# A chunked delta rule: outputs, scan steps and copies in another order, and one subtraction per scan step

## What was changed

- The new values of both directions lie in one slot per scan step: direction 0 uses one half of the partitions, direction 1 the other. `vnew` is indexed by the step's parity and half its number instead of by direction. Both products of `scan_ws` go to one bank, and one subtraction of 128 partitions a step takes the place of two of 64.
- The copies of `u` into `vnew` move from ScalarE to VectorE, after both directions' products.
- The state outputs are cut in two, before and after the update of level 3; the chunk outputs are cut in two around the update of level 4. The row sums go from level 1 to level 2 and into another bank, the next keys' transposes from level 3 to level 4, the differences one level later.
- In the first half of the scan the preparations of the next unit stand at other places; the turned scaled queries go to banks 4 and 5, so that the wait for their copies goes from the first `y` to the first turn of the inverse.
- The scaled values (`make_vb`) of a unit are made in its own first level and no longer before it.

The core of the diff:

```diff
+        def row(d, c):
+            i = chunks(d).index(c)
+            return i % 2, i // 2
...
                 def qe_turn(n, d):
-                    pe.wait_ge(chn_sb, 2 * n + 1 + d)
                     pe.wait_ge(qe_done, 2 * n + d + 1)
-                    turn(d, qe[d], qeT_ps)
+                    pe.wait_ge(x_done[1], n + 1)
+                    turn(4 + d, qe[d], qeT_ps)
...
                     if lv == 0:
                         pe.wait_ge(xturn_sb, n + 1)
-                        pe.wait_ge(qeT_sb, 2 * n + 2)
+                        pe.wait_ge(chn_sb, 2 * n + 2)
...
                     for lv in range(LV):
                         y(n, lv)
                         inv_turn(n, lv)
-                        if n >= 1 and lv == LV - 1:
-                            out_chunks(n - 1)
-                        if n >= 1 and SPLIT + lv < NCHUNK:
-                            scan_ws(n - 1, SPLIT + lv)
+                        if n >= 1:
+                            if SPLIT + lv < NCHUNK:
+                                scan_ws(n - 1, SPLIT + lv)
+                            if lv == 3:
+                                out_states(n - 1, (1, 2), True)
+                            if lv == 4:
+                                out_chunks(n - 1, (1, 2))
                         if lv == 0:
                             gram(n, 1)
                         upd(n, lv)
-                        if n >= 1 and SPLIT + lv < NC1:
-                            scan_kv(n - 1, SPLIT + lv)
+                        if n >= 1:
+                            if SPLIT + lv < NC1:
+                                scan_kv(n - 1, SPLIT + lv)
+                            if lv == 3:
+                                out_states(n - 1, (0, 3), False)
+                            if lv == 4:
+                                out_chunks(n - 1, (0, 3)).then_inc(o_ps, 1)
                         if lv == 1:
                             qk_turn(n)
-                            if more:
-                                rows(n + 1)
-                        if lv == 3:
-                            if n >= 1:
-                                out_states(n - 1)
-                            if more:
-                                tok_k(n + 1)
+                        if lv == 2 and more:
+                            rows(n + 1)
+                        if lv == 4 and more:
+                            tok_k(n + 1)
                     make_u(n)
                     make_w(n)
                     scan_kv(n, 0)
                     if more:
                         channels(n + 1, 0)
+                    scan_ws(n, 1)
+                    if more:
+                        gram(n + 1, 0)
+                    scan_kv(n, 1)
+                    if more:
+                        tok_q(n + 1)
                     if n >= 1:
                         out_turn(n - 1)
+                    scan_ws(n, 2)
                     if more:
-                        tok_q(n + 1)
-                    for i in range(1, SPLIT):
-                        scan_ws(n, i)
-                        if more:
-                            if i == 1:
-                                gram(n + 1, 0)
-                            if i == 3:
-                                x_turn(n + 1)
-                        scan_kv(n, i)
-                        if more:
-                            if i == 1:
-                                channels(n + 1, 1)
-                                tok_v(n + 1)
-                            if i == 3:
-                                qe_turn(n + 1, 0)
-                                qe_turn(n + 1, 1)
+                        channels(n + 1, 1)
+                    scan_kv(n, 2)
+                    scan_ws(n, 3)
+                    if more:
+                        x_turn(n + 1)
+                    scan_kv(n, 3)
+                    if more:
+                        qe_turn(n + 1, 0)
+                        qe_turn(n + 1, 1)
+                        tok_v(n + 1)
...
-                    for d in range(2):
-                        act.wait_ge(u_ps[d], n + 1)
-                        act.activation(vnew[d][:, :, :], ps[:, d, :], ACT.Copy).then_inc(u_sb[d], 1)
...
                 def scan_vnew(n, i):
-                    for d in range(2):
-                        t, half = place(chunks(d)[i])
-                        dve.wait_ge(ws_ps[d], n * NC1 + i)
-                        dve.tensor_tensor(vnew[d][half, t, :], vnew[d][half, t, :], ps[half, 6 + d, 0:P],
-                                          ALU.subtract).then_inc(vnew_done[d], 1)
+                    dve.wait_ge(ws_ps, n * NC1 + i)
+                    dve.tensor_tensor(vnew[i % 2][:, i // 2, :], vnew[i % 2][:, i // 2, :], ps[:, 6, 0:P],
+                                      ALU.subtract).then_inc(vnew_done, 1)
...
-                        if lv == 3 and more:
+                        if lv == 4 and more:
                             differences(n + 1, 1)
                         inverse(n, lv)
...
-                        if lv == 2 and more:
+                        if lv == 3 and more:
                             differences(n + 1, 0)
                     if more:
                         make_kn(n + 1)
+                    for d in range(2):
+                        dve.wait_ge(u_ps, n + 1)
+                        if n >= 1:
+                            dve.wait_ge(o_ps, n)
+                        dve.tensor_copy(vnew[d][:, :, :].rearrange("p t c -> p (t c)"), ps[:, d, :]).then_inc(u_sb[d], 1)
                     if n >= 1:
                         mean_square(n - 1)
                     scan_state(n, 0)
                     if n >= 1:
                         normed_out(n - 1)
+                    scan_vnew(n, 1)
+                    scan_state(n, 1)
                     if more:
                         make_qn(n + 1)
-                    for i in range(1, SPLIT):
-                        scan_vnew(n, i)
-                        scan_state(n, i)
-                        if i == 1 and n >= 1:
-                            gated_out(n - 1)
-                        if i < 3 and more:
-                            make_x(n + 1, i - 1)
+                        make_x(n + 1, 0)
+                    scan_vnew(n, 2)
+                    if more:
+                        make_x(n + 1, 1)
+                    scan_state(n, 2)
+                    if n >= 1:
+                        gated_out(n - 1)
+                    scan_vnew(n, 3)
+                    scan_state(n, 3)
```

More of the change, by code:

```diff
@@ L997, in phase_deltanet @@
         invT_sb = sem("invT_sb")
-        u_ps = [sem(f"u_ps{d}") for d in range(2)]
+        u_ps = sem("u_ps")
         u_sb = [sem(f"u_sb{d}") for d in range(2)]
@@ L1001, in phase_deltanet @@
         w_sb = sem("w_sb")
-        ws_ps = [sem(f"ws_ps{d}") for d in range(2)]
-        vnew_done = [sem(f"vnew_done{d}") for d in range(2)]
+        ws_ps = sem("ws_ps")
+        vnew_done = sem("vnew_done")
         kv_ps = [sem(f"kv_ps{d}") for d in range(2)]
@@ L1144, in tok_k @@
                         pe.wait_ge(qkT_sb, n)
+                        pe.wait_ge(diff_done, 2 * TPG * (n + 1))
                     token_major(2, n, 1, tokk_ps)
@@ L1150, in tok_q @@
                     if n >= 1:
-                        pe.wait_ge(diff_done, 2 * TPG * (n + 1))
+                        pe.wait_ge(qk_done, n)
                     token_major(3, n, 0, tokq_ps)
@@ L1161, in rows @@
                     if n >= 1:
-                        pe.wait_ge(qk_done, n)
+                        pe.wait_ge(qkT_sb, n)
                     for d in range(2):
                         for half in HALVES:
-                            mm = pe.matmul(ps[half, 5 if n == 0 else 3, d * HW:(d + 1) * HW], m["ones"][half, 0:CHUNK],
+                            mm = pe.matmul(ps[half, 5 if n == 0 else 2, d * HW:(d + 1) * HW], m["ones"][half, 0:CHUNK],
                                            gsum[d][half, :, :], start=True, stop=True)
@@ L1250, in inv_turn @@
                     if lv == 0:
-                        pe.wait_ge(x_done[1], n + 1)
+                        pe.wait_ge(qeT_sb, 2 * n + 2)
                     if lv < LV - 1:
@@ L1284, in make_u @@
                         for t in range(TPG):
-                            for half in HALVES:
-                                mm = pe.matmul(ps[half, d, t * P:(t + 1) * P], invT[half, d, t, :], vb[d][half, t, :],
+                            for h, half in enumerate(HALVES):
+                                j, slot = row(d, 2 * t + h)
+                                mm = pe.matmul(ps[half, j, slot * P:(slot + 1) * P], invT[half, d, t, :], vb[d][half, t, :],
                                                start=True, stop=True)
-                        mm.then_inc(u_ps[d], 1)
+                    mm.then_inc(u_ps, 1)
                 def make_w(n):
@@ L1303, in scan_ws @@
                     for d in range(2):
+                        pe.wait_ge(state_done[d], n * NC1 + i)
```

(96 more changed lines are left out.)

1 line of the change is left out of this document (removed).

## What the kernel has to compute

```python
sol = lax.linalg.triangular_solve(lower + jnp.eye(CHUNK), rhs, ...)
u, w = sol[..., :DV], sol[..., DV:]
qk = jnp.einsum("nbhid,nbhjd->nbhij", qc, kc) * decay

def step(S, xs):
    q_i, k_i, u_i, w_i, qk_i, g_i = xs
    v_new = u_i - jnp.einsum("bhck,bhkv->bhcv", w_i, S)
    o = (jnp.einsum("bhck,bhkv->bhcv", q_i * jnp.exp(g_i)[..., None], S)
         + jnp.einsum("bhij,bhjv->bhiv", qk_i, v_new))
    g_last = g_i[..., -1:]
    S = (S * jnp.exp(g_last)[..., None]
         + jnp.einsum("bhck,bhcv->bhkv", k_i * jnp.exp(g_last - g_i)[..., None], v_new))
    return S, o
...
o = o_f + o_b
```

## The kernel as it stood

| | |
|---|---|
| time, median of 3 runs | 2339.87 us (2337.93 to 2341.54) |
| profiled execution, its time and its span | 2339.39 us, 2337.7 us |
| TensorE busy over the whole span | 2167.2 us (93%) |
| VectorE, ScalarE busy over the whole span | 1529.9 us (65%), 1193.0 us (51%) |
| first copy of new values, of the first and of the last unit, starts | 436.3 us, 708.9 us |
| stretch 514 to 553 us, about one unit: TensorE, VectorE, ScalarE busy | 30.60, 21.38, 13.50 us of 39.00 |
| granted clock of TensorE in that stretch | 1.00 |

### One profiled run, no edit

One profiled execution on the slowest core, in us unless ns is written; L12 is line 12 of the kernel. 1 busy time (PEld: TensorE's weight loads), 2 busy tenths in 40 slices (PEclk: granted clock), 3 DMA queues, 4 the chain that ended last, 5 costly groups with the idle time before them and its releaser, 6 DMA issues. The chain is left out here.

```text
span 2337.7 us, 40766 instructions
## 1 busy us (share of the span) xinstructions
PE 2167.2 (93%) x15910; PEld 1757.0 (75%) x15910; DVE 1529.9 (65%) x1783; ACT 1193.0 (51%) x1371; POOL 399.2 (17%) x352
## 2 busy tenths in 40 slices
PE   5999999777777999999949999999999999999997
PEld 2777787666665777787848888888888888888885
DVE  4556410555453444554248988888898888889887
ACT  5232232333332333432227777677777767777775
POOL 5101110232321000001410111111111111111111
PEclk9999999999997999999969999999999999999999
DMA  8545551010012233364249999999999999999997
GB/s 299 163 144 162 145 137 59 17 39 21 30 43 64 82 100 100 113 195 171 109 176 375 372 381 384 388 389 382 383 383 383 382 389 388 383 383 383 383 382 281
DMA packets 271159, 557.60 MB, mean 239 GB/s; under 512 B 15672, under 2 KB 70045, under 8 KB 267965
## 3 DMA queue, kind: packets, MB, share of 16 engines
q1 hardware_dynamic: 261677, 530.16, 62.8%
q0 software_dynamic: 4752, 17.30, 2.8%
q10 hardware_dynamic: 4608, 8.39, 1.0%
HBM read 511.73 MB, written 44.07 MB: 238 GB/s over the span
## 5 line engine op out<-in xcount | busy, mean ns | idle before, releaser
L2693 PE MATMUL ps<-whigh,xeT 128*128 128x512 f32 x2048 | 656.8, 395 | 1.5 <-DVE xeT L2865 1.5
L2873 DVE TENSOR_TENSOR wlow<-hT,whigh 128x2048 fp32r<-128x2048 f32 x192 | 432.3, 2287 | 63.8 <-ACT whigh L2797 63.8
L2693 PEld LDWEIGHTS ps<-whigh,xeT 128*128 128x128 f32 x2048 | 385.8, 188 | 80.7 <-issue 1.9
L2693 PE MATMUL ps<-wlow,xeT 128*128 128x512 f32 x1024 | 399.6, 390 | 0.0
L2797 ACT ACTIVATE whigh<-hT 128x2048 fp32r<-128x2048 f32 x192 | 358.5, 1909 | 10.3 <-PE ps L2693 10.3
L2693 PE MATMUL ps<-whigh,hidT 128*128 128x512 f32 x1024 | 328.0, 391 | 0.0
L2873 DVE TENSOR_TENSOR wlow<-oaT,whigh 128x2048 fp32r<-128x2048 f32 x96 | 216.9, 2288 | 41.5 <-ACT whigh L2797 41.5
L2873 DVE TENSOR_TENSOR wlow<-obT,whigh 128x2048 fp32r<-128x2048 f32 x96 | 218.1, 2286 | 21.1 <-ACT whigh L2797 21.1
L2693 PEld LDWEIGHTS ps<-whigh,hidT 128*128 128x128 f32 x1024 | 192.2, 188 | 40.4
L2693 PEld LDWEIGHTS ps<-wlow,xeT 128*128 128x128 f32 x1024 | 193.3, 189 | 38.1
L2693 PE MATMUL ps<-wlow,hidT 128*128 128x512 f32 x512 | 199.3, 389 | 0.0
(11 more groups left out here) (334 smaller groups left out, 3383.8 us busy)
## 6 DMA issues: line engine op xcount, KB each, us to landing
hT<-in_w_down SPq DMA_DIRECT2D x66, 1024.0 KB, 9.2
obT<-in_w_up SPq DMA_DIRECT2D x64, 1024.0 KB, 9.5
hT<-in_w_up SPq DMA_DIRECT2D x64, 1024.0 KB, 7.2
hT<-in_w_gate SPq DMA_DIRECT2D x62, 1024.0 KB, 9.8
oaT<-in_w_down SPq DMA_DIRECT2D x62, 1024.0 KB, 7.6
oaT<-in_w_gate SPq DMA_DIRECT2D x34, 1024.0 KB, 9.2
obT<-in_w_gate SPq DMA_DIRECT2D x32, 1024.0 KB, 7.1
oaT<-in_w_ada SPq DMA_DIRECT2D x20, 1024.0 KB, 8.2
```

The lines of the kernel that those rows point to most:

```text
L2693: mm = pe.matmul(out, lhs[x], rhs[y], start=start and i == 0, stop=stop and i == 2)
L2873: dve.tensor_tensor(wlow[slot][:, :], raw[(FIRST + x) % RAW_SLOTS], whigh[slot][:, :].bitcast(F32), ALU.subtract).then_inc(low_done, 1)
```

## Expected

No engine was taken as full: VectorE and TensorE hand-overs block behind queued side work. Net 3.3 us a unit at best, 3.0 with friction, over 7.5 units makes 23 us saved: 2317 us, range 2307 to 2330.

## On the chip

Faster: a run takes 1.4% less time than it did.

The changed kernel took 2306.59 us (median of 4 runs, 2306.33 to 2307.75) against 2340.14 us before (also 4 runs): a ratio of 0.9858 with a 95% interval of 0.9841 to 0.9876, 33.5 us less.

A forecast was written before the change was run, and what follows sets the result against it.

The forecast's parts named there:

- first half of the scan, first `scan_kv` to the next inverse: Scan stretch of 13.0 us: single subtractions, an unblocked first step and no wait for query copies save 2.3 us in all.
- level 3 (state outputs split, transposes gone): Inverse, 5.6 us: state outputs split around the update and next keys' transposes moved away save about 1.4 us.
- level 4: Inverse: half the chunk outputs leave the chain, but the other half and the transposes outlast the update, nothing gained.
- the turn of the outputs no longer blocks the first step by its wait (0.6): First half of the scan: the first step is freed of the turn's wait, 0.6 us saved.
- The wait for the copies of the scaled queries: End of the scan's first half: the next inverse no longer waits for these copies, about 0.8 us saved.
- The merged subtraction: First half of the scan: three subtraction pairs of 0.60 us become single instructions put at 0.3, 0.9 us saved.
- The row sums: Inverse: moving them from level 1 to level 2 saves 0.3 us.
- The copies on VectorE: Before the scan: new values' copies run one after the other behind both product halves, starting it about 0.7 us later.
- 3.0 with friction; the first and last units gain only part: Per unit: 3.3 us saved at best, 3.0 with friction; counted over 7.5 units, this makes 23 us.
- The end behind the last unit: After the last unit: no own price, only the last unit's partial gain within 7.5 units making 23 us.
- The route to slower: Scan: copies, late mean square and joint waits add 1 us a unit, TensorE's side work only moves; 2348 us, slower 0.06.
- the late mean square: Scan: with the copies and both directions' joint waits, it was to lengthen the scan by 1 us a unit.

## Looking back

### Why the prediction came out too small

The forecast was 2317 us, a gain of 23; measured were 2306.6 us, a gain of 33.5. The main cause of the gain is the new order of the side work on TensorE and VectorE: with the order of before put back and everything else kept, the kernel took 2329.7 us (0.9949 of before, against 0.9858 for the whole change), so 0.0091 or 21 us hang on the order. The rest is the merged subtraction: cut in two again on top of the old order, the kernel took 2344.3 us (1.0012, the time of before); cut in two in the changed kernel alone, it took 2315.0 us (0.9889, 7 us by the ratios). The mechanism that the prediction named, hand-overs blocked by side work queued ahead of them, was right. Its terms were too small. In a unit without disturbance (no pause of TensorE, full clock), 38.45 us before and 33.22 after:

| piece of a unit | forecast | measured |
|---|---|---|
| first half of the scan, first `scan_kv` to the next inverse | -2.3 | 12.82 to 9.62: -3.20 |
| levels 1 and 2 (row sums moved) | -0.3 | 8.13 to 7.24: -0.89 |
| level 3 (state outputs split, transposes gone) | -1.4 | 5.62 to 3.90: -1.72 |
| level 4 | 0 | 5.55 to 5.41: -0.14 |
| `make_u` to the first `scan_kv` (copies on VectorE) | +0.7 | 2.75 to 3.45: +0.70 |
| sum (level 0 differs by 0.02) | -3.3 | -5.25 |

- **The step that failed: "the turn of the outputs no longer blocks the first step by its wait (0.6)".** It blocked the first step by its wait and by all the work behind it. The state was ready, and its product still stood behind the wait, the turn (0.66 us) and the transposes of the queries (0.60). From the first `scan_kv` to the first product it took 2.65 us before and 1.08 after, 1.57 us gained. With only these two turns put back ahead of that product the piece took 2.82 us (1.26 us a unit remain of the 1.74, as later steps shorten) and the kernel 2319.1 us, 12.5 us more than the changed kernel. The Trainium skill says in TensorE: Matmul & The Clock Gate, "The mechanism" under packing small matmuls, that matmuls start and end in program order, without reordering. The trace agrees: the ready product waited for 1.84 us (619.72 to 621.56) in the run with the scan half's old order.
- **A second blocked hand-over was not priced at all.** The transposes of the next values stood ahead of the second product and waited for the gated outputs: 2.47 us from `scan_kv` to that product before, 1.40 after, 1.07 gained.
- **The wait for the copies of the scaled queries was priced too high**, 0.8 us for what gave 0.26 (last `scan_kv` to the next inverse 2.26 us before, 2.00 after). The transposes of the next values moved into that place, but they are not the reason: with the old order of the scan half, where they stand elsewhere, the piece took 1.56 us and level 0 of the inverse 4.04, together the 5.60 of the changed kernel (2.00 and 3.60; 5.84 before). The wait only moved to the first turn of the inverse, which came 0.81 us after the product there in place of 0.51.
- **The merged subtraction was about right where it was priced**: 0.9 forecast for three steps; the three pieces from product to `scan_kv` fell from 4.55 to 3.77 us, 0.78, which also holds what else moved around them. The piece from the third `scan_kv` to the next product gave 0.48 back (0.89 to 1.37 us): 0.14 because the state updates start later behind other work on VectorE, 0.34 because the product now waits for the updates of both directions (it started 0.40 us after them before, 0.74 after).
- **The row sums** were worth three times their price: levels 1 and 2 fell by 0.89 us. With the whole old order and the row sums at level 1 they took 8.08 us again (4.11 and 3.97); with only the scan half or only levels 3 and 4 put back they stayed at 7.2 to 7.3. No run moved the row sums alone.
- **The copies on VectorE** cost what was forecast, +0.70 us.
- **"3.0 with friction; the first and last units gain only part"**: the second half was right. An average unit gained 4.27 us (38.84 to 34.57) and not the 5.2 of an undisturbed one, because the first stretch between two `make_u` gained 1.25 us (36.24 to 34.99) and the last 3.24 (37.32 to 34.08). The five between them gained 5.07 on average (39.66 to 34.59): pauses and stretches of half clock stand on both sides, 1.2 us a unit before and 1.4 after, so hardly any friction was to be taken off. Of the clock, the seven units had 0.97 granted before, with four stretches of half clock, and 0.99 after, with two. Before, all four lay in the first half of the scan, which took 13.83 to 14.01 us with such a stretch and 12.82 in the two units between that had none. By these lengths two stretches less are worth about 2 us of the 29.9, an estimate; the clock is a small part of the gain.
- **The end behind the last unit** was only counted as part of a unit's gain; it gave 2.9 us (32.72 to 29.86). Part of that is TensorE's clock, granted 0.73 there before and 0.80 after; with two subtractions in the new order the stretch took 34.56 us at 0.64. How the 2.9 us divide is not shown.
- **The route to slower** did not come about. The joint waits are there, but in the units they cost the 0.34 us above and not 1 us; the late mean square shows in no hand-over of the rows.

### What to carry to other kernels

When side work that waits stands ahead of a hand-over in an engine's queue, its price is the time from when the hand-over's input was ready to when the hand-over started, so wait plus all the work queued with it; read it from the timeline as the gap between those two instants, not from the idle time shown at the blocking instruction. Look for such gaps at every hand-over of the loop before adding up, since one that isn't looked for is not priced. And gains that shorten the same queue need not add up: here the merged subtraction was worth 1.22 us of an undisturbed unit with the old order and 0.48 with the new.

### What the runs showed of the hardware

- **The clock in the last scan.** Behind the last unit TensorE has only small products between VectorE's steps, and its granted clock falls to half (0.50), 1.2 of 2.4 GHz. These rows are stretches of the kernel before (three of 4 us, then the whole last scan) and, in the second block, the last scan of the changed kernel, with busy times of PE, PEld, DVE, ACT and POOL, then the granted clock:

```profile
712.00:716.00 4.00, 1.95 (x24) 1.04 (x24) 2.31 (x7) 0.00 (x0) 0.00 (x0) 0.86 0.00 0
716.00:720.00 4.00, 2.58 (x23) 1.43 (x16) 1.79 (x6) 0.00 (x0) 0.00 (x0) 0.50 0.00 0
720.00:724.00 4.00, 2.51 (x22) 1.21 (x20) 1.75 (x6) 0.00 (x0) 0.00 (x0) 0.50 0.02 4
...
708.00:740.00 32.00, 18.88 (x236) 13.47 (x232) 10.90 (x33) 4.12 (x13) 1.45 (x4) 0.71 0.00 1
```

```profile
679.00:707.00 28.00, 14.73 (x220) 10.07 (x212) 10.34 (x29) 2.56 (x10) 2.01 (x2) 0.79 0.00 1
```

  Before, the clock fell after about two steps, and a step then took 2.62 us. After, steps took 2.07 us at full clock and 2.58 us from the fall on. The Trainium skill's page TensorE: Matmul & The Clock Gate, "What's actually happening", says that the throttled clock is the default and that activity releases it; the rows agree in direction, with 0.50 while TensorE waits on VectorE at every step.
- **A joint wait took back what the merged subtraction gave.** At half clock a step was hardly shorter after than before, 2.58 against 2.62 us, though it has one subtraction of 0.29 us in place of two, 0.60. The timeline of the last scan shows why, first of the kernel before, then of the changed one:

```profile
718.89 0.61 DVE L1606 SCALAR_TENSOR_TENSOR obT<-obT,tab,ps 128x128 f32<-128x128 f32 x2 [0.89 <-PE ps L1323]
...
719.29 0.95 PE L1308 MATMUL ps<-obT,wT 128*64 128x128 f32 x4 [0.45 <-DVE obT L1606]
720.02 0.60 DVE L1594 TENSOR_TENSOR vnew<-vnew,ps 64x128 f32<-64x128 f32 x2 [0.52 <-PE ps L1308]
```

```profile
692.19 0.61 DVE L1614 SCALAR_TENSOR_TENSOR obT<-obT,tab,ps 128x128 f32<-128x128 f32 x2 [0.81 <-PE ps L1332]
...
692.94 0.69 PE L1316 MATMUL ps<-obT,wT 128*64 128x128 f32 x4 [0.81 <-DVE obT L1614]
693.67 0.29 DVE L1602 TENSOR_TENSOR vnew<-vnew,ps 128x128 f32<-128x128 f32 x1 [0.88 <-PE ps L1316]
```

  Before, the first direction's product started 0.40 us after the state updates began, while the second update still ran. After, the products start 0.75 us behind that instant, when both updates are done. With two subtractions and the joint waits a step took 2.88 us.
- **Pauses of TensorE inside a row of matmuls.** In the changed kernel's units TensorE stood still four times, for 0.57 to 1.25 us, between matmuls of one group that waited for nothing the trace shows, and twice for 0.28 and 0.33 us; before, it did so for 0.79, 0.53 and 0.20 us, and the run with the whole old order and one subtraction had none. One of them (start, length, and in the bracket the idle time ahead):

```profile
526.59 0.35 PE L1234 MATMUL ps<-inv,xTd 64*64 64x64 f32 x9 [1.08 <-issue]
```

  What causes them stays open.
